# Gate chunks of an input projection in three passes, with S5 work and block states moved behind the levels

## Chip, cores and metric

One core of a Trainium2 chip runs the whole program. The metric is the device time of one execution in microseconds; lower is better.

## What is computed

One inference step of a decoder of two layers, for 256 prompt positions and 8 samples. Each layer normalizes x, projects it once to all inputs of four head groups (S5, HGRN2, GLA, RetNet) and their gates, runs the four, and projects the gated result back:

```python
for l in range(DEPTH):                       # mixer_layer, DEPTH = 2
    h = rmsnorm(x, p['norm_w'])
    proj = jnp.einsum('bld,dn->bln', h, p['w_in']).astype(f32)
    ...
    y_s5, s5_re, s5_im = s5_branch(s5_u, ...)
    o_hg, hg_new = gated_chunk_scan(split_heads(hg_q, HG_HEADS), ...)
    o_gla, gla_new = gated_chunk_scan(split_heads(gla_q, GLA_HEADS) * GLA_DK ** -0.5, ...)
    o_ret, ret_new = retention_chunk_scan(rq, rk, split_heads(ret_v, RET_HEADS), ret0.astype(f32))
    mix = jnp.concatenate([y_s5 * jax.nn.silu(s5_z), y_hg * jax.nn.silu(hg_z),
                           y_gla * jax.nn.silu(gla_z), y_ret * jax.nn.silu(ret_z)], axis=-1)
    x = x + jnp.einsum('bln,nd->bld', mix, p['w_out'].astype(f32))
```

All of it is float32: D = 1024, 264 columns (256 prompt positions and 8 samples).

## The kernel before

Activations lie transposed, channels on the 128 partitions and the 264 columns along the free dimension. The input projection is cut into NCH = 25 chunks of 128 output channels; each is a sum over KT = 8 tiles of h, so 8 program matmuls 128x128 by 128x264 (`product`, L571). The plain float32 matmul appears in the trace as two hardware matmuls. The order of the chunks is the list CHUNKS with the names C_F0 to C_U1, and behind these NP = 17 the NZ = 8 gate chunks, which ScalarE takes through SiLU into `zs`. Weights come through a ring of RING = 12 half chunks of 256 KB (`wring`), filled by SyncE's DMA queue six chunks ahead; a slot is free when TensorE has used it.

Every engine has its program written out by hand, and engines wait for each other with semaphores. TensorE's program puts the small products of the branches between the chunks: behind C_I0 and the next four chunks one of five `level`s of HGRN2 and GLA (masked block products, whose operands VectorE rescales from level to level); the transposes of values and keys (`turn`, copied back by ScalarE's `turned`); the rotary product (`rotate`), the `diagonal`, the `block_states`, of which VectorE forms the running states (`carry`); the retention scores (`ret_scores`), which VectorE multiplies with the decays (`ret_decay`); and S5: `s5_turn` and `s5_response` make the transposed input matrix and the response within a chunk of four positions, `s5_inputs` the scan's inputs, VectorE's `s5_scan` scans them, `s5_outputs` makes y, and `s5_gelu` and a tanh of ScalarE follow. Products of the branches share five PSUM banks `wk`, chunks take three others, `pr`, in turn.

Behind the last gate chunk come the head means of RetNet (`ret_means`), the six head norms (`head_norms`), the S5 gate (`glu_gate`) and the output projection. Its first two chunks are plain (`project_out_plain`, L860), the other six take three passes over parts rounded to fp32r (`project_out`, L880):

```python
for p, (w, a) in enumerate(((w_hi, a_hi), (w_hi, a_lo), (w_lo, a_hi))):
    mm = nc.tensor.matmul(ring_bank(layer, i)[:, 0:TT], w[:, j % WSLOTS, n, :], a[:, k, :], ...
```

The high parts are ScalarE's rounding copies (`high_part`, L969; `high_operand`, L975), the low parts VectorE's differences (`low_part`, L1598; `low_operand`, L1593); for three chunks GpSimd's DMA queue makes them (`split_weights`). Behind the last gate chunk ScalarE loads the table of logarithms (`use_logs`), negates one high part (`negated_high`, L1083) and takes the norms' logarithms (L1141).

## Time and profile before

| | us |
|---|---|
| median of three runs | 336.71 (336.07 to 336.92) |
| the profiled execution | 337.35 |
| its span in the trace | 335.5 |
| TensorE matmuls busy | 318.3 (95%) |
| VectorE busy | 218.7 (65%) |
| ScalarE busy | 100.8 (30%) |
| GpSimd busy | 43.1 (13%) |
| mean granted clock of TensorE | 0.985 of full speed |

All rows come from the profiled execution. PE is TensorE's matmul, PEld its weight load, DVE VectorE, ACT ScalarE, POOL GpSimd, SP SyncE. A busy share says how long an engine had an instruction in work, not that it sets the end. The chain of waits is followed back from the last instruction to what released it, and so names the work that does set the end; starts and lengths there are of pieces without a gap. Matmuls overlap in the pipe, so a piece's length over its count is the spacing, and the mean duration of one is longer.

### The profile page before, as it was taken

To read this page: it belongs to the slowest core of one execution; us is meant where nothing else is said; L and a number is where in the kernel's file an instruction comes from. 1 tells how busy PE (TensorE), PEld (TensorE's weight loads), DVE (VectorE), ACT (ScalarE), POOL (GpSimd) and SP (SyncE) were. 2 spreads that over 40 slices of the span, in tenths; PEclk is the share of its full clock that TensorE was granted. 3 is DMA by queue.
4 is the path that set the end of the run, shared out by engine and by line. 5 is a ranking of instruction groups with operands and counts; after the bars stand their busy time and mean duration, and the time that the engine had idled before them with its cause. 6 is when DMAs were issued, how large, how long until landed. Compare 5 with 4: busy or idle time off the path is not lost.

```text
span 335.5 us, 7013 instructions
## 1 busy us (share of the span) xinstructions
PE 318.3 (95%) x2854; PEld 270.9 (81%) x2854; DVE 218.7 (65%) x493; ACT 100.8 (30%) x206; POOL 43.1 (13%) x81
## 2 busy tenths in 40 slices
PE   4999998999999999899999999999999999989991
PEld 3788887878888897788988888878888889878990
DVE  3489499956625984858659546674643588586644
ACT  5242200150430011495215500124222010169421
POOL 3004850006000000233000000000500000022000
PEclk9699999999999999999999999999999999999998
DMA  7988722232543522789936573232346162498803
GB/s 274 289 279 298 278 91 98 69 122 74 154 120 87 182 76 65 262 109 268 400 122 185 164 244 96 93 96 91 108 128 180 23 187 69 102 276 153 251 3 129
DMA packets 43601, 52.83 MB, mean 157 GB/s; under 512 B 21040, under 2 KB 22640, under 8 KB 43568
## 3 DMA queue, kind: packets, MB, share of 16 engines
q1 hardware_dynamic: 40400, 45.71, 43.6%
q0 software_dynamic: 1728, 6.29, 8.4%
q10 hardware_dynamic: 1440, 0.37, 0.5%
q8 instruction: 23, 0.38, 0.4%
q14 instruction: 10, 0.08, 0.1%
HBM read 47.31 MB, written 4.72 MB: 155 GB/s over the span
## 4 chain that ended last, share of the span: by engine, by line
PE 83%; DVE 6%; ACT 4%; DMA 4%; issue 1%; POOL 0%; DVEq 0%; POOLq 0%
PE pr L571 47%; PE pr L880 9%; PE pr L592 3%; DMA w_lo<-in_w_out 3%; PE wk L701 2%; PE pr L860 2%; PE wk L672 2%; PE wk L778 2%; DVE att L1445 1%; PE wk L716 1%; PE wk L705 1%; DMA parm<-in_par 1%; PE wk L654 1%; PE wk L770 1%; PE wk L629 1%; PE wk L641 1%
## 5 line engine op out<-in xcount | busy, mean ns | idle before, releaser
L571 PE MATMUL pr<-h,wring 128*128 128x264 f32 x736 | 171.6, 389 | 0.0
L571 PEld LDWEIGHTS pr<-h,wring 128*128 128x128 f32 x736 | 137.2, 190 | 25.0 <-issue 1.5
L880 PE MATMUL pr<-a_hi,w_hi 128*128 128x264 f32 x96 | 27.7, 289 | 0.6 <-DMA w_lo<-in_w_out 0.6
L880 PE MATMUL pr<-a_hi,w_lo 128*128 128x264 f32 x96 | 27.2, 283 | 0.0
L880 PE MATMUL pr<-a_lo,w_hi 128*128 128x264 f32 x96 | 27.2, 283 | 0.0
L1070 ACT ACTIVATE zs<-pr 128x264 f32<-128x264 f32 x16 | 6.2, 390 | 68.6 <-PE pr L571 65.7
L999 ACT ACTIVATE v<-pr 128x264 f32<-128x264 f32 x12 | 4.7, 388 | 47.3 <-PE pr L571 47.3
L880 PEld LDWEIGHTS pr<-a_hi,w_hi 128*128 128x128 f32 x96 | 18.1, 188 | 0.9 <-DVE x L1603 0.8
L1445 DVE COPY_PREDICATED att<-masks,wk 128x512 f32<-128x512 int32 x20 | 17.7, 954 | 1.0
L880 PEld LDWEIGHTS pr<-a_lo,w_hi 128*128 128x128 f32 x96 | 18.1, 188 | 0.1
L880 PEld LDWEIGHTS pr<-a_hi,w_lo 128*128 128x128 f32 x96 | 18.0, 188 | 0.0
L983 ACT ACTIVATE h<-x 128x264 f32<-128x264 f32 x24 | 9.4, 420 | 26.7 <-DVE x L1603 24.6
L1764 POOL DMA_DIRECT2D w_hi<-in_w_out x6 | 3.5, 593 | 107.3 <-PE wk L790 99.3
L1164 DVE SCALAR_TENSOR_TENSOR h<-x,parm,u 128x264 f32<-128x264 f32 x24 | 10.0, 489 | 8.7 <-ACT u L962 8.7
L592 PE MATMUL pr<-zs,wring 128*128 128x264 f32 x32 | 10.6, 487 | 4.4 <-DVE zs L1170 4.4
L860 PE MATMUL pr<-zs,wring 128*128 128x264 f32 x64 | 14.6, 386 | 0.0
L701 PEld LDWEIGHTS wk<-qe,k 64*128 64x128 f32 x160 | 10.5, 187 | 4.4 <-issue 2.8
L1742 POOL COPY f<-eb 128x24 f32<-128x24 f32 x2 | 0.4, 203 | 106.0 <-DVE kd L1484 80.1
L860 PEld LDWEIGHTS pr<-zs,wring 128*128 128x128 f32 x64 | 12.2, 190 | 2.1
L701 PE MATMUL wk<-qe,k 64*128 64x64 f32 x160 | 12.2, 270 | 0.9 <-DVE qe L1434 0.9
L592 PEld LDWEIGHTS pr<-zs,wring 128*128 128x128 f32 x32 | 7.6, 242 | 6.3 <-issue 4.6
L1603 DVE TENSOR_TENSOR x<-x,pr 128x264 f32<-128x264 f32 x16 | 6.7, 428 | 9.1 <-PE pr L880 9.0
(283 smaller groups left out, 504.4 us busy)
## 6 DMA issues: line engine op xcount, KB each, us to landing
wring<-in_w_in SPq DMA_DIRECT2D x100, 256.0 KB, 3.2
wring<-in_w_out SPq DMA_DIRECT2D x20, 256.0 KB, 4.3
w_hi<-in_w_out POOLq DMA_DIRECT2D x6, 512.0 KB, 6.1
w_lo<-in_w_out POOLq DMA_DIRECT2D x6, 512.0 KB, 6.8
x<-in_xt SPq DMA_DIRECT2D x2, 528.0 KB, 4.7
out_y<-h SPq DMA_DIRECT2D x4, 264.0 KB, 2.1
ss<-in_hg_in SPq DMA_DIRECT2D x2, 512.0 KB, 4.0
qm<-sample_values SPq DMA_DIRECT2D x8, 128.0 KB, 3.2
```

The lines of the kernel that those rows point to most:

```text
L571: mm = nc.tensor.matmul(ring_bank(layer, i)[:, 0:TT], wring[:, slot, n, :], h[:, k, :], start=(k == 0), stop=(k == KT - 1))
L592: mm = nc.tensor.matmul(ring_bank(layer, C_F0)[:, 0:TT], wring[:, slot, n, :], xw[:, k, :], start=(k == 0), stop=(k == KT - 1))
L672: mm = nc.tensor.matmul(wk[rows, 4, a:a + 72], w[rows], data[rows], start=(k == 0), stop=(k == 2), skip_group_check=True)
L701: nc.tensor.matmul(wk[:, 2 * (n % 2) + r, a:a + 64], k3[rows, t, S], right[rows, t, T, :], start=True, stop=True)
L778: mm = nc.tensor.matmul(wk[rows, kind, TP * t + BL * b:TP * t + BL * b + BL], st, q, start=False, stop=(t == 1 and b == NB - 1), skip_grou ...
L860: mm = nc.tensor.matmul(ring_bank(layer, i)[:, 0:TT], wring[:, slots[2 * m + k // KH][0], k % KH, :], zs[:, k, :], start=(k == MIX_ORDER[0 ...
L880: mm = nc.tensor.matmul(ring_bank(layer, i)[:, 0:TT], w[:, j % WSLOTS, n, :], a[:, k, :], start=(first and n == 0 and p == 0), stop=(not f ...
L983: step(fn(h[:, k, :], x[:, k, :], ACT.Square), sq_ready)
L1070: step(fn(zs[:, i - NP, :], ring_bank(layer, i)[:, 0:TT], ACT.Silu), chunk_evac)
L1164: step(stt(out=h[:, k, :], in0=x[:, k, :], scalar=par(weights + k), in1=rstd, op0=ALU.mult, op1=ALU.mult), signal)
L1445: step(nc.vector.copy_predicated(out[:, :, part], mk, data[:, :, part]), lvl_used if g else None)
L1603: step(tt(x[:, m, :], x[:, m, :], ring_bank(layer, NCH + 8 + m)[:, 0:TT], ALU.add), out_used)
```

## The change

The eight gate chunks are computed as the output projection is: x_hi x g_hi, x_lo x g_hi and x_hi x g_lo, with fp32r operands. ScalarE makes g_hi (four half-chunk slots, three of which lie over k3 and eb) and x_hi, VectorE makes g_lo in place in the weight ring and x_lo in place in h. Since x_lo overwrites h, VectorE waits for the last of the 17 plain chunks first, and the first gate chunk takes its three passes one after the other.

The order of chunks changes: U0 and U1 come behind I1, the GLA values GV0 and GV1 behind RK. The S5 products, the rotary product, the transposes, the block states, the scores and the outputs are put behind other chunks, the scan is cut in two (`s5_scan`, `s5_scan_end`), the carry in halves, and the head means come ahead of the last gate chunk. SyncE's transfers of U rows, of the S5 block kernel and of sample values move with them. The diff in its core, first constants, SyncE and TensorE:

```diff
+GSLOTS = 4
...
-(C_F0, C_LR, C_F1, C_Q0, C_Q1, C_GQ, C_GK, C_I0, C_I1, C_GV0, C_GV1,
- C_RQ, C_RK, C_RV0, C_RV1, C_U0, C_U1) = range(NP)
-
-CHUNKS = [768, 2048, 896, 512, 640, 1536, 1664, 1024, 1152, 1792, 1920, 2320, 2448, 2576, 2704, 0, 128,
+(C_F0, C_LR, C_F1, C_Q0, C_Q1, C_GQ, C_GK, C_I0, C_I1, C_U0, C_U1,
+ C_RQ, C_RK, C_GV0, C_GV1, C_RV0, C_RV1) = range(NP)
+
+CHUNKS = [768, 2048, 896, 512, 640, 1536, 1664, 1024, 1152, 0, 128, 2320, 2448, 1792, 1920, 2576, 2704,
...
+        g_own = sb("g_own", KH, P, dt=F32R)
+        g_hi = [g_own[:, :, :]] + [over(f"g_hi{n + 1}", k3, 3, KH, P)[:, n, :, :] for n in range(3)]
+        g_lo = over("g_lo", wring, RING, KH, P)
+        x_hi = sb("x_hi", KT, TT, dt=F32R)
+        x_lo = over("x_lo", h, KT, TT)
...
-        BANK_TURN = list(range(USES))
+        BANK_TURN = list(range(NCH - 1)) + [NCH, NCH + 1, NCH - 1] + list(range(NCH + 2, USES))
...
-                    if i == NCH - 3:
+                    if i == C_U1 + RING // 2:
                         u_to_rows(layer)
-                    if i == NCH - 1:
+                    if i == NCH - 5:
...
+                    if i == NCH - 1:
                         sp.wait_ge(vs_out, 16 * (layer + 1))
                         sp.wait_ge(s5v_done, layer + 1)
                         for kind in range(3):
                             sample_values(layer, kind)
+                for i in range(KT):
...
+            def project_first_gate(layer):
...
+                pe.wait_ge(xhi_ready, layer * 2 + 2)
+                for k in range(KT):
+                    half, n = divmod(k, KH)
+                    if n == 0:
+                        pe.wait_ge(ghi_ready, layer * 2 * NZ + half + 1)
+                    nc.tensor.matmul(bank, g_hi[half][:, n, :], x_hi[:, k, :], start=(k == 0), stop=False)
...
+                    nc.tensor.matmul(bank, g_lo[:, gate_slot(layer, half), n, :], x_hi[:, k, :], start=False, stop=False)
+                for k in range(KT):
+                    half, n = divmod(k, KH)
+                    if n == 0:
+                        pe.wait_ge(xlo_ready, layer * 2 + half + 1)
+                    mm = nc.tensor.matmul(bank, g_hi[half][:, n, :], x_lo[:, k, :], start=False, stop=(k == KT - 1))
+                    if n == KH - 1:
+                        mm.then_inc(proj_done if half else half_done, 1)
...
+            def project_gate(layer, i):
...
+                for half in range(2):
+                    j = 2 * (i - NP) + half
+                    pe.wait_ge(glo_ready, layer * 2 * NZ + j + 1)
+                    hi, slot = g_hi[j % GSLOTS], gate_slot(layer, j)
+                    for n in range(KH):
+                        k = KH * half + n
+                        nc.tensor.matmul(bank, hi[:, n, :], x_hi[:, k, :], start=(k == 0), stop=False)
+                        nc.tensor.matmul(bank, hi[:, n, :], x_lo[:, k, :], start=False, stop=False)
+                        mm = nc.tensor.matmul(bank, g_lo[:, slot, n, :], x_hi[:, k, :], start=False, stop=(k == KT - 1))
+                    mm.then_inc(proj_done if half else half_done, 1)
...
             def diagonal(layer):
...
-                pe.wait_ge(lvl_used, layer * NL + NL)
+                pe.wait_ge(s5v_used, layer + 1)
...
             def gated_outputs(layer, kind):
...
-                pe.wait_ge(s5v_used, layer + 1)
-                pe.wait_ge(lvl_used, layer * NL + NL)
+                pe.wait_ge(attr_ready, layer + 1)
...
+                    elif i < NP:
+                        project(layer, i)
+                    elif i == NP:
+                        project_first_gate(layer)
                     else:
-                        project(layer, i)
+                        project_gate(layer, i)
...
-                    if i == C_GV1:
+                    if i == C_RK:
...
-                        turn(layer, 0, [v[:, t, P * b:P * b + P] for b in range(2) for t in range(2)])
-                    if i == C_RQ:
-                        chunk_out(pe, layer, C_GV1)
-                        turn(layer, 1, [v[:, 2 + t, P * b:P * b + P] for b in range(2) for t in range(2)])
-                    if i == C_RK:
+                        turn(layer, 4, [v[:, t, P * b:P * b + P] for b in range(2) for t in range(2)])
                         pe.wait_ge(op_ready, (layer + 1) * (NL + 1))
+                        pe.wait_ge(lvl_used, layer * NL + NL - 1)
                         turn(layer, 2, [k3[:, t, 0:P] for t in range(3)])
                         turn(layer, 3, [k3[:, t, P:TP] for t in range(3)])
+                    if i == C_GV0:
+                        s5_turn(layer)
+                        rotate(layer)
+                        s5_response(layer)
+                    if i == C_GV1:
+                        s5_inputs(layer)
                     if i == C_RV0:
-                        rotate(layer)
+                        chunk_out(pe, layer, C_GV1)
+                        pe.wait_ge(resp_read, layer + 1)
+                        turn(layer, 4, [v[:, 2 + t, P * b:P * b + P] for b in range(2) for t in range(2)])
                         diagonal(layer)
                     if i == C_RV1:
                         block_states(layer)
-                    if i == C_U0:
+                    if i == NP:
                         chunk_out(pe, layer, C_RV1)
+                        pe.wait_ge(tr_evac, layer * 6 + 4)
                         turn(layer, 4, [v[:, 4 + t, P * b:P * b + P] for b in range(2) for t in range(2)])
-                    if i == C_U1:
+                    if i == NP + 1:
+                        s5_outputs(layer, 0)
+                    if i == NP + 2:
+                        s5_outputs(layer, 1)
+                    if i == NP + 3:
+                        ret_scores(layer)
                         pe.wait_ge(rqm_ready, layer + 1)
-                        turn(layer, 5, [kd[:, P * b:P * b + P] for b in range(2)])
-                    if i == NP:
-                        ret_scores(layer)
-                    if i == NP + 1:
-                        s5_turn(layer)
-                        s5_response(layer)
-                    if i == NP + 2:
-                        s5_inputs(layer)
-                    if i == NCH - 3:
-                        s5_outputs(layer, 0)
+                        pe.wait_ge(y_evac, layer * 2 + 2)
+                        turn(layer, 4, [kd[:, P * b:P * b + P] for b in range(2)])
+                    if i == NP + 4:
                         gated_outputs(layer, 0)
-                        s5_outputs(layer, 1)
                         gated_outputs(layer, 1)
-                ret_outputs(layer)
-                sample_outputs(layer, 0)
-                sample_outputs(layer, 1)
-                project(layer, NCH - 1)
-                ret_means(layer)
+                        ret_outputs(layer)
+                    if i == NP + 5:
+                        sample_outputs(layer, 0)
+                        sample_outputs(layer, 1)
+                    if i == NP + 6:
+                        ret_means(layer)
+                project_gate(layer, NCH - 1)
                 head_norms(layer)
```

Then ScalarE (`input_high` on) and VectorE (`input_low` on):

```diff
+            def input_high(layer):
...
+                for half in (slice(0, KH), slice(KH, KT)):
+                    step(fn(x_hi[:, half, :], h[:, half, :], ACT.Copy), xhi_ready)
+
+            def gate_high(layer, i):
+
+                for j in (2 * (i - NP), 2 * (i - NP) + 1):
...
+                        act.wait_ge(*((proj_done, layer * NCH + i - 1) if j % 2 else (half_done, layer * (NCH + KT) + i - 1)))
+                    step(fn(g_hi[j % GSLOTS], wring[:, slot, :, :], ACT.Copy), ghi_ready)
...
                 evac(layer, C_GV0, v[:, 2, :])
+                s5_turned(layer)
+                use_silu()
+                act.wait_ge(angles_ready, layer + 1)
+                sines(sinc, cosc)
+                input_high(layer)
                 evac(layer, C_GV1, v[:, 3, :])
-                turned(layer, 0, vt[:, :, 0:2, :])
...
+                gate_high(layer, NP)
                 evac(layer, C_RV0, v[:, 4, :])
+                turned(layer, 3, 4, vt[:, :, 2:4, :])
+                gate_high(layer, NP + 1)
                 evac(layer, C_RV1, v[:, 5, :])
...
+                silu(layer, NP)
+                gate_high(layer, NP + 2)
+                turned(layer, 4, 4, vt[:, :, 4:6, :])
+                silu(layer, NP + 1)
+                gate_high(layer, NP + 3)
+                s5_evac(layer, 0)
+                silu(layer, NP + 2)
+                gate_high(layer, NP + 4)
+                s5_evac(layer, 1)
+                silu(layer, NP + 3)
+                gate_high(layer, NP + 5)
+                turned(layer, 5, 4, krt[:, :, :])
+                act.wait_ge(tin_ready, layer + 1)
+                step(fn(yt2, yt2, ACT.Tanh, scale=GELU_C), tanh_ready)
+                silu(layer, NP + 4)
+                gate_high(layer, NP + 6)
+                act.wait_ge(yb_ready, layer + 1)
+                y_to_rows(act, layer, 1)
+                silu(layer, NP + 5)
+                gate_high(layer, NP + 7)
+                silu(layer, NP + 6)
+                silu(layer, NP + 7)
...
+            def input_low(layer):
+                dve.wait_ge(proj_done, layer * NCH + NP)
+                for n, half in enumerate((slice(0, KH), slice(KH, KT))):
+                    dve.wait_ge(xhi_ready, layer * 2 + n + 1)
+                    step(tt(x_lo[:, half, :], h[:, half, :], x_hi[:, half, :].bitcast(F32), ALU.subtract), xlo_ready)
...
+            def gate_low(layer, i):
+
+                for j in (2 * (i - NP), 2 * (i - NP) + 1):
+                    dve.wait_ge(ghi_ready, layer * 2 * NZ + j + 1)
+                    slot = gate_slot(layer, j)
+                    step(tt(g_lo[:, slot, :, :], wring[:, slot, :, :], g_hi[j % GSLOTS].bitcast(F32), ALU.subtract), glo_ready)
...
+            def s5_scan_end(layer):
...
-            def carry(layer):
...
-                for b in range(NB):
+                for b in blocks:
...
+                s5_chunk_angles(layer)
                 rotary(layer)
+                s5_within(layer)
+                gate_low(layer, NP)
+                s5_scan(layer)
+                gate_low(layer, NP + 1)
                 diagonal(layer)
-                carry(layer)
-                s5_chunk_angles(layer)
+                input_low(layer)
+                s5_scan_end(layer)
+                gate_low(layer, NP + 2)
+                carry(layer, range(0, NB // 2))
+                gate_low(layer, NP + 3)
+                carry(layer, range(NB // 2, NB))
+                gate_low(layer, NP + 4)
+                s5_gelu(layer)
+                s5_gelu_end(layer)
                 ret_decay(layer)
-                s5_within(layer)
-                s5_scan(layer)
+                gate_low(layer, NP + 5)
                 sample_states(layer)
-                s5_gelu(layer)
+                gate_low(layer, NP + 6)
                 gather_outputs(layer, 0)
-                s5_gelu_end(layer)
                 gather_outputs(layer, 1)
+                gate_low(layer, NP + 7)
                 gather_outputs(layer, 2)
                 gather_samples(layer)
```

What this does to the order, at three places. First TensorE, layer 0, from chunk RV1 (the first row) on (block states L730 and L735, transposes L716). Before:

```order
L571 MATMUL pr<-h,wring 128x264 x8
L730 MATMUL wk<-tok 64x64 x16
L735 MATMUL wk<-tok 32x64 x16
L730 MATMUL wk<-tok 64x64 x16
L735 MATMUL wk<-tok 32x64 x16
L571 MATMUL pr<-h,wring 128x264 x8
L716 MATMUL wk<-cs,v 128x128 x4
L571 MATMUL pr<-h,wring 128x264 x8
L716 MATMUL wk<-cs,kd 128x128 x2
```

and now (block states L779 and L784, the first gate chunk in its three passes L598, L603, L608, then transposes):

```order
L584 MATMUL pr<-h,wring 128x264 x8
L779 MATMUL wk<-tok 64x64 x16
L784 MATMUL wk<-tok 32x64 x16
L779 MATMUL wk<-tok 64x64 x16
L784 MATMUL wk<-tok 32x64 x16
L598 MATMUL pr<-x_hi,g_own 128x264 x4
L598 MATMUL pr<-x_hi,g_hi_49 128x264 x4
L603 MATMUL pr<-x_hi,g_lo 128x264 x8
L608 MATMUL pr<-x_lo,g_own 128x264 x4
L608 MATMUL pr<-x_lo,g_hi_49 128x264 x4
L766 MATMUL wk<-cs,v 128x128 x4
```

The block states stay behind RV1; the first gate chunk now follows at once, its x_lo products last; behind these transposes come the second gate chunk and the S5 outputs.

Second VectorE, layer 0, from the diagonal's product on (first row). Before, the carry (L1470, L1467) and the S5 angles follow, then the retention decays:

```order
L1453 TENSOR_TENSOR v<-v,wk 128x2x256 x2
L1470 COPY s<-wk 128x3x64
L1467 SCALAR_TENSOR_TENSOR s<-s,tsum,wk 128x64 x21
L1245 TENSOR_TENSOR lev<-turn,cs 128x512
L1247 TENSOR_SCALAR lev<-lev 128x512
L1249 TENSOR_TENSOR sinc<-lev 128x512
L1250 TENSOR_SCALAR lev<-lev 128x512
L1252 TENSOR_SCALAR lev<-lev 128x512
L1254 TENSOR_TENSOR cosc<-lev 128x512
L1489 TENSOR_TENSOR gates<-wk,cs 128x4x256
```

and now the low parts of h, then the end of the scan, then the low parts of the third gate chunk:

```order
L1560 TENSOR_TENSOR v<-v,wk 128x2x256 x2
L1267 TENSOR_TENSOR x_lo<-h,x_hi 128x1056 x2
L1482 SCALAR_TENSOR_TENSOR lev<-lev 128x512
L1483 SCALAR_TENSOR_TENSOR lev<-lev 128x512
L1485 TENSOR_TENSOR lev<-lev,cosc 128x512
L1486 TENSOR_TENSOR lev<-lev,sinc 128x512
L1488 TENSOR_TENSOR sr<-lev 128x8x63
L1489 TENSOR_TENSOR s5f<-lev 128x8
L1491 TENSOR_TENSOR lev<-lev,sinc 128x512
L1492 TENSOR_TENSOR lev<-lev,cosc 128x512
L1494 TENSOR_TENSOR si<-lev 128x8x63
L1495 TENSOR_TENSOR s5f<-lev 128x8
```

The scan's end stands right behind the low parts of h, and the carry behind it.

Third VectorE again, from the second half of the carry to the retention decays (L1596, L1597), which stood right behind the S5 angles before:

```order
L1574 SCALAR_TENSOR_TENSOR s<-s,tsum,wk 128x64 x12
L1274 TENSOR_TENSOR g_lo<-wring,g_own 128x512
L1274 TENSOR_TENSOR g_lo<-wring,g_hi_49 128x512
L1637 TENSOR_TENSOR lev<-lev 128x576
L1639 TENSOR_SCALAR lev<-lev 128x576
L1641 TENSOR_TENSOR lev<-lev 128x576
L1646 SCALAR_TENSOR_TENSOR lev<-lev 128x576
L1596 TENSOR_TENSOR gates<-wk,cs 128x4x256
L1597 TENSOR_TENSOR gates<-wk,cs 128x4x128
L1274 TENSOR_TENSOR g_lo<-wring,g_hi_50 128x512
L1274 TENSOR_TENSOR g_lo<-wring,g_hi_51 128x512
```

Ahead of the decays now stand the fifth gate chunk's low parts and the whole of the gelu (L1637 to L1646), whose last row waits for ScalarE's tanh.

## Rows read from the trace of the kernel before

**Rows 1.** The page: busy time, share of the span and instructions by engine.

```profile
PE 318.3 (95%) x2854; PEld 270.9 (81%) x2854; DVE 218.7 (65%) x493; ACT 100.8 (30%) x206; POOL 43.1 (13%) x81
```

**Rows 2.** Chain that ended last, layer 0: start us, length us, work, count.

```profile
57.80 0.59 PE wk L716 x4
...
67.68 0.39 ACT ke L999
...
69.10 3.56 PE pr L571 x16
...
78.81 0.42 PE wk L730 x32
...
80.44 3.76 PE pr L571 x16
84.19 0.44 PE wk L716 x4
...
88.41 3.56 PE pr L571 x16
...
93.48 3.76 PE pr L571 x16
...
107.05 10.88 PE pr L571 x48
117.93 1.65 PE wk L672 x48
...
126.48 3.76 PE pr L571 x16
...
134.71 3.77 PE pr L571 x16
```

**Rows 3.** Behind layer 0's last gate chunk: TensorE's timeline, then the same chain.

```profile
138.31 1.05 PE L832 MATMUL pr<-v,cs 128*128 128x264 f32 x4
139.20 1.50 PE L841 MATMUL pr<-lev,cs 128*128 128x264 f32 x6
...
140.21 1.06 ACT w_lo L1083
...
141.60 0.73 PE pr L841 x2
```

**Rows 4.** Three passes: chain, layer 1; a stretch (length, PE, PEld, DVE, ACT, POOL, clock).

```profile
309.63 17.44 PE pr L880 x144
...
160.00:170.00 10.00, 10.00 (x85) 10.00 (x84) 6.08 (x14) 2.31 (x5) 0.00 (x0) 1.00 1.01 379
```

**Rows 5.** ScalarE's high part; VectorE's low parts and dearest 128x512 (busy us, mean ns).

```profile
L969 ACT ACTIVATE w_hi<-wring x12: 614/615/617, 155.8 to 319.7; 128x512 fp32r<-128x512 f32 x12
...
L1598 DVE TENSOR_TENSOR w_lo<-wring,w_hi 128x512 fp32r<-128x512 f32 x12 | 7.8, 689 | 1.7 <-ACT w_hi L969 1.4
L1593 DVE TENSOR_TENSOR a_lo<-zs,a_hi 128x1056 fp32r<-128x1056 f32 x4 | 5.0, 1300 | 1.4 <-ACT a_hi L975 1.4
L1500 DVE TENSOR_TENSOR ss<-ss,qm 128x512 f32<-128x512 f32 x8 | 8.2, 1094 | 0.1
```

**Rows 6.** Tanh; stretches of scan's end, sample states; sum of carry, decay, gelu, gelu end.

```profile
127.15 0.68 ACT L1128 ACTIVATE lev<-lev 128x576 f32<-128x576 f32 x1 [2.84 <-DVE lev L1534]
...
111.15:117.80 6.65, 6.65 (x31) 5.45 (x29) 6.48 (x11) 0.47 (x2) 0.00 (x0) 1.00 0.68 222
118.70:125.10 6.40, 6.40 (x186) 6.20 (x184) 6.35 (x6) 0.82 (x2) 0.00 (x0) 1.00 0.18 62
...
sum 9.82, PE 9.82 PEld 8.62 DVE 9.39 ACT 1.50 POOL 1.95; mean PE 2.46 PEld 2.16 DVE 2.35 ACT 0.38 POOL 0.49
```

**Rows 7.** SyncE's DMA queue, layer 0: start us, length us, transfer, count.

```profile
110.71 6.29 SPq L447 DMA_DIRECT2D qm<-sample_values  x12
```

**Rows 8.** The start: TensorE's timeline (idle before); a stretch with clock 0.50.

```profile
8.75 5.62 PE L592 MATMUL pr<-zs,wring 128*128 128x264 f32 x12 [4.36 <-DVE zs L1170]
...
9.00:12.00 3.00, 3.00 (x8) 2.25 (x9) 2.48 (x7) 0.39 (x1) 0.00 (x0) 0.50 1.02 355
```

More of the change, by code:

```diff
@@ L399, in ring_slot, with gate_use, gate_slot @@
             return ring_use(layer, j) % RING
+        def gate_use(layer, j):
+            return layer * 2 * RCH + 2 * NP + j
+        def gate_slot(layer, j):
+            return gate_use(layer, j) % RING
         def part_ready(eng, n, k):
@@ L521, in _ @@
                         sp.dma_start(wg, w_glu[layer]).then_inc(wg_in, 16)
-                for i in range(KT):
-                    if not PLAIN <= i < PLAIN + BY_DMA:
-                        chunk(w_out[layer, i])
-                    if i == 0:
+                    if i == NCH - 1:
                         sp.wait_ge(vs_out, 16 * (layer + 1))
@@ L529, in _ @@
                             sample_values(layer, kind)
+                for i in range(KT):
+                    if not PLAIN <= i < PLAIN + BY_DMA:
+                        chunk(w_out[layer, i])
                     if i == 3:
@@ L623, in s5_turn @@
                 pe.wait_ge(bb_ready, layer + 1)
-                pe.wait_ge(attr_ready, layer + 1)
+                pe.wait_ge(lvl_used, layer * NL + NL)
                 for n, src in enumerate((bb_re, bb_im)):
@@ L648, in s5_inputs @@
                 pe.wait_ge(gtr_evac, layer * 2 + 2)
+                pe.wait_ge(r2_used, layer + 1)
                 for n in range(2):
@@ L662, in s5_outputs @@
                     pe.wait_ge(tmat_in, 16 * 8 * (layer + 1))
+                    pe.wait_ge(tr_evac, layer * 6 + 5)
                 if n:
@@ L742, in rotate @@
                 chunk_out(pe, layer, C_RK)
-                pe.wait_ge(lvl_used, layer * NL + NL)
+                pe.wait_ge(tr_evac, layer * 6 + 3)
                 for n in range(2):
@@ L782, in ret_outputs @@
             def ret_outputs(layer):
+                pe.wait_ge(attr_ready, layer + 1)
+                pe.wait_ge(tr_evac, layer * 6 + 6)
                 heads = [slice(0, 64), slice(64, 128)]
@@ L1106, in _ @@
                 evac(layer, C_I1, v[:, 1, :])
[L1107 to L1115 removed]
+                s5_in_rows(layer, C_U0, 0)
@@ L1453, in diagonal, with carry @@
                     step(tt(dst, dst, wk[:, 0:2, TP * kind:TP * kind + TP], ALU.mult), diag_used if kind else None)
-            def carry(layer):
+            def carry(layer, blocks):
                 dve.wait_ge(kv_done, layer + 1)
```

86 lines of the change are left out of this document (42 added, 44 removed).

## The prediction

> **What bounds the kernel now.** I read the busy shares first, then the chain of waits that ended last, in order of time, then the groups of instructions of ScalarE and VectorE, and at last single stretches by engine. The reader is to see in the busy shares that TensorE is busy nearly throughout and VectorE two thirds of the time [rows 1]. The chain shows what that means for the part that is changed: from the end of one chunk to the end of the next it is TensorE's own work, without a gap of note, up to the end of the last gate chunk at 138.5 us in layer 0; waits on ScalarE come into it before one chunk (67.68) and behind the last (140.21) [rows 2, 3]. So in the input stage a microsecond less of TensorE's work is a microsecond less of time, as long as the engines that feed it keep up.
>
> **What a gate chunk costs.** The eight gate chunks of layer 0 stand in the chain with 3.56, then 3.76 (three of that length, one row shown first and one last of them), three together in 10.88, and 3.77 at the end [rows 2]: 3.56 + 3 x 3.76 + 10.88 + 3.77 = 29.5 us; layer 1 repeats this. A chunk is 16 hardware matmuls; it takes 3.56 behind a product on the whole array (69.10, behind transposes) and 3.76 behind one on a part of it (80.44, behind the block states), so such a change costs 0.2. The output projection runs the three-pass form already: 144 such matmuls in 17.44 us, 0.121 each [rows 4]. A gate chunk becomes 24 of them, 2.91. Four of the eight follow work on a part of the array (the first, behind the block states; the third and fourth, behind S5 outputs; the seventh, behind the sample outputs): 8 x 2.91 + 4 x 0.2 = 24.1. That is **-5.4 us a layer**.
>
> One rule speaks against it. In the output projection TensorE and its weight load are both busy for all of a 10.00 us stretch, with 85 matmuls and 84 loads in it [rows 4], so at this very shape the loads lie beside the matmuls. The Trainium skill, TensorE: Matmul & The Clock Gate, Part 3 (What overlaps and what doesn't), says that a weight load overlaps with matmuls in flight only when it goes to another row group, which full 128-row weights never do. By that rule three passes would pay three loads in the open and the sum would come out as rival 3, 365.1 instead of 330.1; the trace disagrees.
>
> **The moved TensorE work.** Ahead of RK, two groups of four transposes leave (0.59 each [rows 2]), and the two chunks behind them then follow a level product instead (2 x 0.2 back): -0.8. Behind RK, TensorE needs 1.42 us until the next chunk (67.68 to 69.10), since the second group of three transposes waits for ScalarE's copies of RK and of the first group [rows 2]; with two banks more this becomes 10 transposes at 0.11 (four take 0.44): -0.3. The four of the GLA values come back behind RV0: +0.44. The four plain chunks behind RK cost the same as before. Together **-0.7**. The two head means take 0.89 behind the last chunk now, from 138.31 to 139.20 [rows 3]; they move ahead of the last gate chunk: **+0.9** there. They free nothing behind it: TensorE's next head norm starts at 141.60, when ScalarE has done the last SiLU, a table load, a negated copy of 1.06 and a first logarithm [rows 3], and all that still hangs on the last gate chunk. So the stretch behind that chunk stays as long as it is, and only idles more.
>
> **The feeding engines.** ScalarE gets 16 high parts a layer, 0.6 us each [rows 5], plus two copies of h. It was busy 30% of the span [rows 1], and a high part may start when the gate chunk two before is done, some 3 us ahead of need. I cost it at nothing: TensorE's other chunk hides it, and without that cover it would be 1.2 a chunk.
>
> VectorE is tighter. I count from the end of RV1, t = 0, because the low part of h overwrites h and so cannot start before. TensorE alone would do the block states 1.6 (78.81 to 80.44 [rows 2]), the first gate chunk 3.1, four transposes 0.44, the second gate chunk 2.9, and stand at the first S5 outputs at t = 8.1. VectorE, in its new order: two low parts of h 2.6 (1.30 each, as for the operand of the output projection [rows 5]), then the end of the scan 6.65 [rows 6]. Its s_ready comes at t = 9.2. **TensorE waits 1.1.** It goes on: S5 outputs 1.65, third gate chunk 3.1, S5 outputs 1.65, fourth 3.1, scores 1.5 (88.41 + 3.56 to 93.48 [rows 2]), two transposes 0.2, fifth 2.9, at t = 23.3, and there the gated outputs now wait for attr_ready, as they share banks with the scores. VectorE from 9.3: the low parts of a chunk are 1.3 (7.8 for twelve, so 0.65 each in a pair [rows 5]), of three chunks 3.9; carry, gelu, gelu end and decay 9.8 in all; and about 1.0 of waiting for a tanh of 0.7 [rows 6], which stands on ScalarE behind the copy of the transposed keys (t = 20.9). attr_ready comes at t = 24.1. **TensorE waits 0.8.** Then TensorE has work: gated outputs 5.25 (117.93 to 126.48 less two S5 outputs), sixth gate chunk 2.9, retention and sample outputs 4.5 (130.24 to 134.71 [rows 2]), seventh 3.1, and needs the gathered outputs at t = 39.8. VectorE does two low parts 1.3, sample states 6.4 [rows 6], two low parts 1.3, two gathers, the last low parts once ScalarE has them (37), and the last gathers by about 39. No wait, by less than 1 us. The third chunk's low parts are ready 0.2 before TensorE wants them, the fourth's about 1.
>
> So two waits, **+1.9 a layer**. What is queued behind VectorE's wait for the end of RV1 is just this: the scan's end, and through it both waits.
>
> SyncE and GpSimd. The U rows go out at the end of U1 and are used behind the fourth chunk after it, formerly the third. The sample values are issued behind the load of the last gate chunk, from t = 9, twelve in 6.3 us [rows 7], landed before t = 20 and wanted at 25.5. GpSimd's loads of output weights start when the retention outputs do, earlier than now. I cost these at nothing: weights come six chunks ahead, and a late sample value would first eat 5 us of spare time.
>
> **The sum.** -5.4 - 0.7 + 0.9 + 1.9 = -3.3 us a layer, -6.6 for both. The profiled execution took 337.35 (span 335.5), so 330.75; the median of the three runs, 336.71, is 0.64 below it, so **330.1**. A measurement of this kernel can tell about 0.3% from no change, 1 us.
>
> **Bounds of what is not shown.** No row has VectorE subtract in place in the weight ring while TensorE reads its neighbours. From below, nothing waits: both waits gone, -5.2 a layer, 326.3. From above, the dearest pass of VectorE over 128x512 takes 1094 ns [rows 5]. I take 0.65, since the output projection's low parts read the same ring in the same shape and type; they differ only in where they write.
>
> **Rivals.**
> 1. VectorE becomes the bound. Ahead of attr_ready it has 6 low parts and the two of h, in all 10.1 times 512 elements. At 0.8 us for 512 instead of 0.65 this is +1.5 a layer, 333.1. It decides between faster and slower at 0.98, where 10.1 x 0.33 = 3.3 eats the whole gain; at 1.09 it is -3.3 + 4.4 = +1.1 a layer, **338.9, slower than before**. For: in my schedule VectorE has hardly a gap over 24 us. Against: the twelve low parts of the output projection agree at 689 ns. Chance 0.15 that it ends above 332.5, and 0.04 more that it is slower than before.
> 2. VectorE has more room than I count (the tanh comes sooner, the scan's end takes less): one wait or none, 326.3 to 328. Chance 0.10.
> 3. The change does not do what it says, since loads come into the open when the weights sit in several tiles: at the plain matmul's 0.2225 (3.56 / 16) a gate chunk is 24 x 0.2225 = 5.3, the eight with their changes 43.5 instead of 29.5, and with -0.7 + 0.9 and no wait on VectorE the kernel takes 28.4 more, **365.1**. It decides at 148 ns a matmul (8 x 24 x 0.148 + 0.8 = 29.3, where nothing is left), against the 121 of the rows. Chance 0.02, as all rows at this shape speak against it. The Trainium skill's rule above would end here.
> 4. The clock. Behind the last gate chunk TensorE idles 0.9 now (140.70 to 141.60 [rows 3]) and would idle 1.8. In the output projection behind it the granted clock is 1.00, 2.4 GHz [rows 4]; after 4.36 of idle at the start it was 0.50, 1.2 GHz, and 12 matmuls took 5.62 instead of 2.67 [rows 8], 3 us lost. Once a layer that would eat the gain: 336.1, within a microsecond of before. 1.8 is nearer to 0.9 than to 4.36. Chance 0.03.
> 5. The gain is given back in the output projection, whose last weights come by transfers that start behind the same SiLU. I expect this to shift with it. Chance of no change 0.04.
>
> **How the numbers follow.** My forecast, 328 to 332.5, has 0.62. Of rival 1's 0.15, up to 334 takes about half. The range from 326.2 to 334.0 holds the forecast, rival 2 and that half, and leaves out 0.2 (the other half, rival 1's slow end, and rivals 3 to 5). Faster by over 0.3%: 0.62 + 0.10 + 0.15 = 0.87; same 0.07 (rivals 4 and 5); slower 0.06 (0.04 from the dear end of rival 1, 0.02 from rival 3).
>
> **What would show it.** Three-pass gate matmuls 0.121 apart and a chunk of 2.9 to 3.1; low parts near 0.65; TensorE idle about 1.1 ahead of the first S5 outputs, released by VectorE's scan, and 0.8 ahead of the first gated outputs, released by the decay product; no idle of note ahead of gate chunks; 3.1 us from the end of the last gate chunk to the fourth head norm, as now. It is wrong if gate chunks wait for low parts, if the clock falls behind the last chunk, or if that last stretch changes.

## The result, and the profile after

The changed kernel takes 332.89 us, the median of five runs (332.13 to 334.31), against 336.71 of the kernel before beside it: a ratio of 0.9904, 95% interval 0.9887 to 0.9920. The sign is as forecast and the time lies in the range, but of the 6.6 us forecast only about half came: 3.8 by the medians, 3.2 by the ratio (2.7 to 3.8 by its interval).

The profiled execution took 332.89 us (span 331.1). Its page, busy time by engine, beside [rows 1]:

```profile
PE 307.8 (93%) x2982; PEld 269.4 (81%) x2982; DVE 247.4 (75%) x529; ACT 121.2 (37%) x242; POOL 44.9 (14%) x81
```

The stretch of a layer in which everything of the change lies runs from the first level's products to the first product of the output projection. One line for each layer: start and end, length, busy time of TensorE, its weight load, VectorE, ScalarE and GpSimd, then the clock. Of the kernel before:

```profile
39.35:144.82 105.47, 103.11 (x1110) 86.52 (x1110) 74.14 (x159) 23.95 (x56) 15.32 (x32) 1.00 0.40 118
197.82:302.34 104.52, 103.04 (x1109) 86.52 (x1109) 66.24 (x132) 23.95 (x56) 8.06 (x16) 1.00 0.42 122
```

and of the changed one:

```profile
38.17:141.99 103.82, 98.36 (x1173) 86.11 (x1173) 88.54 (x177) 34.13 (x74) 16.27 (x32) 1.00 0.39 120
195.18:297.97 102.79, 98.29 (x1173) 86.11 (x1173) 80.64 (x150) 34.13 (x74) 8.94 (x16) 1.00 0.43 127
```

A layer is 1.65 and 1.73 us shorter, where 3.3 was forecast. TensorE's busy time shrank by 4.75, and its idle time (length less busy) grew from 2.36 and 1.48 to 5.46 and 4.50, by 3.1 and 3.0. The rest of the span's difference (335.5 to 331.1) is 1.2 at the start, where 12 products of the first chunk took 4.76 here against 5.62 [rows 8], and -0.2 between the layers. Those products are the same work in both kernels and took 4.45 to 5.62 in the profiles of the runs below as well, whatever the edit, so the 1.2 does not belong to the change.

Where TensorE idles is in its timeline, layer 0 (start, length, line, work, count; in brackets the idle time ahead and who ended it), beside [rows 2, 3]:

```profile
84.78 0.60 PE L766 MATMUL wk<-cs,v 128*128 128x128 f32 x4
86.65 1.10 PE L738 MATMUL wk<-zs,cs 128*128 128x256 f32 x4 [1.27 <-issue]
...
96.73 0.60 PE L766 MATMUL wk<-cs,v 128*128 128x128 f32 x4
97.08 0.37 PE L623 MATMUL pr<-x_hi,g_hi 128*128 128x264 f32 x1
97.29 0.28 PE L624 MATMUL pr<-x_lo,g_hi 128*128 128x264 f32 x1
97.41 0.28 PE L625 MATMUL pr<-x_hi,g_lo 128*128 128x264 f32 x1
...
101.21 0.34 PE L727 MATMUL wk<-ub,tmat 64*64 64x72 f32 x4 [0.97 <-DVE si L1494]
...
102.85 0.39 PE L623 MATMUL pr<-x_hi,g_own 128*128 128x264 f32 x1
103.08 0.29 PE L624 MATMUL pr<-x_lo,g_own 128*128 128x264 f32 x1
103.20 0.28 PE L625 MATMUL pr<-x_hi,g_lo 128*128 128x264 f32 x1
...
105.96 0.34 PE L727 MATMUL wk<-ub,tmat 64*64 64x72 f32 x4
...
116.25 0.66 PE L817 MATMUL wk<-att,tok 128*64 128x128 f32 x8 [0.62 <-DVE gates L1597]
...
135.49 1.50 PE L890 MATMUL pr<-lev,cs 128*128 128x264 f32 x6
138.77 1.60 PE L890 MATMUL pr<-lev,cs 128*128 128x264 f32 x6 [1.79 <-ACT qm L1232]
```

The reader is to see four idle times. Two were forecast: 0.97 ahead of the first S5 outputs (1.1) and 0.62 ahead of the gated outputs (0.8). The 1.79 behind the last gate chunk is the 0.9 of before plus the head means that moved away, as forecast. The first, 1.27 ahead of the diagonal products, was not. Its row names no releaser; `diagonal` waits for s5v_used, VectorE's last reading of the scan's inputs, and in layer 1 the waits list has that release by name:

```profile
PE wk L727 <- DVE si L1494: 1.9, 2, 1.0
PE wk L738 <- issue: 1.3, 1, 1.3
PE wk L817 <- DVE gates L1597: 1.2, 2, 0.6
PE wk L738 <- DVE s5n L1470: 1.1, 1, 1.1
```

The products of three passes start 0.12 apart, as forecast (97.29 to 97.41). The second one of a chunk comes 0.21 to 0.32 behind the first, and ahead of work on a part of the array the next product starts 0.2 behind the last: the chunk from 102.85 to 105.96 takes 3.11, and the eight take 3.0 to 3.2 each from start to start, waits left out. Behind work on the whole array that first gap is no loss: the four transposes ahead of the chunk at 97.08 take 0.35 (from 96.73), where ahead of a plain chunk they take 0.44 [rows 2], so the gap only lies on the other side of the chunk's first row.

VectorE's timeline shows why it is late for the diagonal products:

```profile
78.48 0.69 DVE L1448 COPY resp<-wk 16x512 f32<-16x512 f32 x1
79.21 1.66 DVE L1452 TENSOR_TENSOR resp<-resp,skip 16x128 f32<-16x128 f32 x2
80.90 1.42 DVE L1274 TENSOR_TENSOR g_lo<-wring,g_own 128x512 fp32r<-128x512 f32 x1
82.25 1.53 DVE L1274 TENSOR_TENSOR g_lo<-wring,g_hi 128x512 fp32r<-128x512 f32 x1
83.80 0.69 DVE L1464 TENSOR_TENSOR lev<-wk,cosc 128x512 f32<-128x512 f32 x1
...
86.21 0.34 DVE L1470 TENSOR_TENSOR s5n<-s5t,wk 128x64 f32<-128x64 f32 x2
...
92.17 2.43 DVE L1267 TENSOR_TENSOR x_lo<-h,x_hi 128x1056 fp32r<-128x1056 f32 x2 [1.91 <-PE pr L584]
...
104.85 1.28 DVE L1274 TENSOR_TENSOR g_lo<-wring,g_hi 128x512 fp32r<-128x512 f32 x2
...
113.70 0.76 DVE L1646 SCALAR_TENSOR_TENSOR lev<-lev 128x576 f32<-128x576 f32 x1 [1.52 <-ACT lev L1218]
```

and GpSimd's, in the same moments:

```profile
78.63 4.59 POOL L1874 TENSOR_TENSOR ss<-ss,f 128x512 f32<-128x512 f32 x4
```

The first two low parts take 1.42 and 1.53 us, where a pair later takes 1.28 in all (104.85). All slow instructions start within the 4.59 us in which GpSimd multiplies the sample states by their decays. By itself that is a coincidence in time; the runs below test it.

### The profile page after: what moved, and what is told of

It reads as the page before. It is cut to its first block, busy times and chain, and to the rows that moved or that the text cites. A ratio compares the mean times of both kernels' runs of the same rounds, so it can differ in the third digit from the quotient of the medians.

```text
span 331.1 us, 7371 instructions
## 1 busy us (share of the span) xinstructions
PE 307.8 (93%) x2982; PEld 269.4 (81%) x2982; DVE 247.4 (75%) x529; ACT 121.2 (37%) x242; POOL 44.9 (14%) x81
## 4 chain that ended last, share of the span: by engine, by line
PE 72%; DVE 16%; ACT 4%; DMA 4%; issue 2%; POOL 0%; DVEq 0%; POOLq 0%
PE pr L584 28%; PE pr L929 9%; PE pr L623 3%; PE pr L624 3%; PE pr L625 3%; DMA w_lo<-in_w_out 3%; PE pr L645 3%; PE wk L756 2%; PE pr L909 2%; PE wk L727 2%; PE wk L825 2%; DVE att L1552 1%; DVE x_lo L1267 1%; PE wk L760 1%; DMA parm<-in_par 1%
## 5 line engine op out<-in xcount | busy, mean ns | idle before, releaser
L584 PE MATMUL pr<-h,wring 128*128 128x264 f32 x480 | 112.3, 390 | 0.0
L584 PEld LDWEIGHTS pr<-h,wring 128*128 128x128 f32 x480 | 89.6, 190 | 17.4 <-issue 1.5
L625 PE MATMUL pr<-x_hi,g_lo 128*128 128x264 f32 x112 | 31.7, 283 | 0.0
L623 PE MATMUL pr<-x_hi,g_hi 128*128 128x264 f32 x88 | 26.1, 297 | 0.0
L624 PE MATMUL pr<-x_lo,g_hi 128*128 128x264 f32 x88 | 25.0, 285 | 0.0
L625 PEld LDWEIGHTS pr<-x_hi,g_lo 128*128 128x128 f32 x112 | 21.1, 188 | 0.0
L1274 DVE TENSOR_TENSOR g_lo<-wring,g_hi 128x512 fp32r<-128x512 f32 x24 | 17.4, 754 | 3.2 <-ACT g_hi L1053 3.2
L623 PEld LDWEIGHTS pr<-x_hi,g_hi 128*128 128x128 f32 x88 | 16.6, 189 | 0.3
L624 PEld LDWEIGHTS pr<-x_lo,g_hi 128*128 128x128 f32 x88 | 16.6, 188 | 0.1
L909 PE MATMUL pr<-zs,wring 128*128 128x264 f32 x64 | 14.6, 386 | 0.0
```

The costliest lines, as they stand in the source:

```text
L584: mm = nc.tensor.matmul(ring_bank(layer, i)[:, 0:TT], wring[:, slot, n, :], h[:, k, :], start=(k == 0), stop=(k == KT - 1))
L623: nc.tensor.matmul(bank, hi[:, n, :], x_hi[:, k, :], start=(k == 0), stop=False)
L624: nc.tensor.matmul(bank, hi[:, n, :], x_lo[:, k, :], start=False, stop=False)
L625: mm = nc.tensor.matmul(bank, g_lo[:, slot, n, :], x_hi[:, k, :], start=False, stop=(k == KT - 1))
L909: mm = nc.tensor.matmul(ring_bank(layer, i)[:, 0:TT], wring[:, slots[2 * m + k // KH][0], k % KH, :], zs[:, k, :], start=(k == MIX_ORDER[0 ...
L1274: step(tt(g_lo[:, slot, :, :], wring[:, slot, :, :], g_hi[j % GSLOTS].bitcast(F32), ALU.subtract), glo_ready)
```

## The experiments

Every run is set beside the kernel before, five rounds each. The stretches are those above, by the start of the same instructions.

| kernel | us (median) | ratio to before, 95% | stretch, layer 0 and 1 |
|---|---|---|---|
| changed | 332.89 | 0.9904 [0.9887, 0.9920] | 103.82, 102.79 |
| three passes undone | 337.25 | 1.0019 [1.0008, 1.0030] | 105.84, 104.88 |
| decays later | 329.19 | 0.9785 [0.9763, 0.9807] | 102.39, 101.44 |
| recurrences first | 331.37 | 0.9849 [0.9825, 0.9872] | 102.84, 101.77 |
| retention decay first | 330.52 | 0.9823 [0.9799, 0.9847] | 103.21, 102.11 |
| these three edits | 327.36 | 0.9737 [0.9714, 0.9760] | 101.28, 100.32 |
| scan inputs first | 330.04 | 0.9816 [0.9789, 0.9843] | 102.40, 101.45 |
| scan inputs, recurrences, retention decay first | 326.62 | 0.9706 [0.9679, 0.9734] | 100.61, 99.70 |

**The three passes undone.** TensorE's loop calls `project` for all gate chunks, and the calls of the four helpers go:

```diff
-                    elif i == NP:
-                        project_first_gate(layer)
                     else:
-                        project_gate(layer, i)
+                        project(layer, i)
...
-                gate_high(layer, NP)
...
-                gate_low(layer, NP)
...
-                input_low(layer)
```

> The three passes undone: the changed kernel's order of chunks and S5 work, its buffers and waits, but the gate chunks as plain products, with none of the four kinds of high and low parts on ScalarE and VectorE. Theory: the new order alone gains nothing, and the whole gain comes from the passes. A plain chunk took 3.69 us where a chunk in three passes takes 3.1 with its change of pace at either end, so 8 of them cost 4.7 us a layer more; the waits ahead of the diagonal products (1.27) and of the first S5 outputs (0.95) go, since VectorE has none of the low parts: +2.5 a layer, 337.9 us, 0.3% above the kernel before (ratio 1.003). Rival, by the terms of the forecast: the order alone gains 0.7 a layer of TensorE time and has no wait of its own beyond the 0.6 ahead of the gated outputs, so that it comes to 336.5 or less (ratio under 1.000). Of the change of pace: a plain chunk behind S5 outputs or transposes should begin without the gap of 0.1 us at either end, if that gap belongs to the change between the two kinds of products.

The same rows as above, of this kernel:

```profile
38.48:144.32 105.84, 103.16 (x1110) 86.28 (x1109) 75.15 (x159) 24.02 (x56) 15.87 (x32) 1.00 0.41 118
197.60:302.48 104.88, 103.08 (x1109) 86.28 (x1109) 67.19 (x132) 24.02 (x56) 8.51 (x16) 1.00 0.43 125
```

So the new order by itself is 0.36 us a layer slower than the kernel before, next to nothing of it in TensorE's busy time (103.16 against 103.11). From here to the changed kernel, the passes take 4.8 off TensorE's busy time and put 2.7 to 2.8 on its idle time. None of the three waits for VectorE is here, the 0.62 included, so all three come with the passes.

The 4.8 is less than the passes save. A product lasts 0.28 us in the rows and the next one starts 0.12 behind it, so ahead of a wait the end of the last product counts as busy, which otherwise lies beside its successor. TensorE's rows around the second gate chunk, in this kernel:

```profile
96.22 0.60 PE L766 MATMUL wk<-cs,v 128*128 128x128 f32 x4
96.66 3.73 PE L584 MATMUL pr<-h,wring 128*128 128x264 f32 x16
100.31 0.34 PE L727 MATMUL wk<-ub,tmat 64*64 64x72 f32 x4
```

and in the last kernel of the table, where nothing waits here (24 products from 95.19 on, first one shown):

```profile
94.83 0.60 PE L766 MATMUL wk<-cs,v 128*128 128x128 f32 x4
95.19 0.37 PE L623 MATMUL pr<-x_hi,g_hi 128*128 128x264 f32 x1
...
98.28 0.34 PE L727 MATMUL wk<-ub,tmat 64*64 64x72 f32 x4
```

From the transposes to the S5 outputs it is 4.09 against 3.45, 0.64 less; between two S5 outputs a plain chunk takes 3.76 (101.96 to 105.72) against 3.11, 0.65 less. Eight times 0.65 is 5.2, and that is also the difference of the two kernels' stretches (105.84 and 104.88 against 100.61 and 99.70). So a chunk of three passes loses at its ends what a plain one loses: about 0.1 at each end that meets work on a part of the array, nothing beside work on the whole array (a plain chunk takes 3.56, 3.65 and 3.76 with none, one and two such ends). The time, 337.25, lies between the two expectations (337.9, and 336.5 or less); what decides is the ratio, whose interval lies just above 1: the order alone gains nothing.

**GpSimd's decays later.**

```diff
                 sample_gates(layer)
+                pool.wait_ge(s5v_used, layer + 1)
                 for n in range(4):
                     decay_sample_state(layer, n)
```

> The one edit: GpSimd waits for the end of VectorE's S5 scan inputs before it multiplies the sample states by their decays. Theory: in the changed kernel these four products (4.59 us a layer) run beside VectorE's additions to resp (1.66 us for two, where 0.59 before) and its first two low parts (2.95 us for two, where the later pairs take 1.28), and that is what makes TensorE wait 1.27 us a layer ahead of the diagonal products. Then here the additions are back at 0.6 us and the first two low parts at 1.3, the wait ahead of the diagonal products is gone, and the time falls by about 2.5 us to 330.4 (ratio to the kernel before 0.983). The four products now begin beside the second pair of low parts, which should be the slow ones (2.5 to 3 us); VectorE has 1.9 us of idle time right behind. Rival: the first low parts are slow because they write into the ring while it is being loaded, or because they are the first of their kind: then they stay at 1.4 to 1.5 us each wherever GpSimd works, the wait stays, and the time stays at 332.9 (0.990).

VectorE's timeline in this run, then GpSimd's:

```profile
79.06 0.59 DVE L1452 TENSOR_TENSOR resp<-resp,skip 16x128 f32<-16x128 f32 x2
79.86 0.69 DVE L1274 TENSOR_TENSOR g_lo<-wring,g_own 128x512 fp32r<-128x512 f32 x1 [0.21 <-ACT g_own L1053]
80.47 0.68 DVE L1274 TENSOR_TENSOR g_lo<-wring,g_hi 128x512 fp32r<-128x512 f32 x1
...
83.97 0.69 DVE L1474 TENSOR_TENSOR lev<-lev 128x512 f32<-128x512 f32 x1
84.58 1.53 DVE L1475 TENSOR_TENSOR lev<-lev 128x512 f32<-128x512 f32 x1
86.41 2.59 DVE L1274 TENSOR_TENSOR g_lo<-wring,g_hi 128x512 fp32r<-128x512 f32 x2 [0.31 <-ACT g_hi L1053]
```

```profile
84.08 5.83 POOL L1874 TENSOR_TENSOR ss<-ss,f 128x512 f32<-128x512 f32 x4 [5.67 <-DVE s5n L1470]
```

The slowness went with GpSimd. The additions to resp and the first low parts are back at their own times, the second pair of low parts takes 2.59 and a product of the scan (L1475) 1.53. The wait ahead of the diagonal products is gone, and the stretches shrank by 1.43 and 1.35. The rival, that the first low parts are slow of themselves, falls. (The time fell by 3.7, more than two stretches: ahead of layer 1 a wait of TensorE for a transfer of output weights, 0.8 us in the changed kernel's profile, is not in this one. It is 0 to 1.6 in the profiles here. It is also missing with the retention decay first and with these three edits; what sets it was not tried, so stretches are compared.)

**Scan inputs first.** The other way to part the two: GpSimd stays, VectorE changes its order.

```diff
-                gate_low(layer, NP)
                 s5_scan(layer)
+                gate_low(layer, NP)
                 gate_low(layer, NP + 1)
```

> The one edit: on VectorE the S5 scan's inputs run ahead of the first pair of low parts; GpSimd's decays stay where the changed kernel has them. So the decays now run beside products that read PSUM on one side. Theory: only an instruction with both inputs in SBUF waits for GpSimd's. Then the additions to resp are slow as in the changed kernel (1.66 us), the four products that read PSUM take 0.68 us each with GpSimd's decays beside them, the first pair of low parts behind them takes 1.3 us again, the scan's inputs are done near 83.7 us, ahead of TensorE at 85.4, and the wait ahead of the diagonal products is gone: 1.27 a layer, 330.4 (ratio 0.981). Rival: VectorE is slow beside GpSimd whatever it reads: then these products take about 1.4 us each and the wait stays or grows, 332.9 (0.990) or more.

VectorE's timeline, then GpSimd's:

```profile
80.12 1.66 DVE L1452 TENSOR_TENSOR resp<-resp,skip 16x128 f32<-16x128 f32 x2
82.14 0.69 DVE L1464 TENSOR_TENSOR lev<-wk,cosc 128x512 f32<-128x512 f32 x1 [0.35 <-PE wk L708]
82.75 0.68 DVE L1465 TENSOR_TENSOR lev<-wk,sinc 128x512 f32<-128x512 f32 x1
...
86.13 0.68 DVE L1274 TENSOR_TENSOR g_lo<-wring,g_own 128x512 fp32r<-128x512 f32 x1
```

```profile
79.55 4.14 POOL L1874 TENSOR_TENSOR ss<-ss,f 128x512 f32<-128x512 f32 x4
```

GpSimd works from 79.55 to 83.69. The additions, with both inputs in SBUF, are slow as before; the scan's products, which read `wk` in PSUM on one side, take their 0.68 beside it. The stretches are those of the run with the later decays (102.40, 101.45).

**Recurrences first.** `s5_scan_end` is cut behind its two recurrences, and these (`s5_scans`) stand ahead of the low part of the input:

```diff
                 diagonal(layer)
+                s5_scans(layer)
                 input_low(layer)
                 s5_scan_end(layer)
```

> The one edit: VectorE's two recurrences of the S5 scan (2.42 us) run ahead of the low part of the input, in the 1.91 us in which VectorE now waits for the last plain chunk. Theory: what TensorE waits for ahead of the first S5 outputs (0.95 us a layer) is VectorE's scan, held up behind the low part of the input. The low part then ends 0.5 us later than now, which its first reader, over 1 us behind it, does not feel; the scan ends 1.9 us earlier; the wait is gone, and the time falls by 1.9 us to 331.0 (ratio 0.985). Rival: the first gate chunk's last pass now waits for the low part of the input, or the wait ahead of the gated outputs grows by as much as the other shrinks: 332.9 (0.990), or up to 1 us more.

The wait of 0.97 is gone in both layers, the 0.62 ahead of the gated outputs stays at 0.6, and the stretches shrank by 0.98 and 1.02. The median is 331.4 instead of 331.0.

**Retention decay first.**

```diff
                 s5_gelu(layer)
+                ret_decay(layer)
                 s5_gelu_end(layer)
-                ret_decay(layer)
```

> The one edit: VectorE multiplies the retention scores by their decays ahead of the end of the S5 gelu, so that it does not wait for ScalarE's tanh first. Theory: TensorE's 0.62 us a layer ahead of the gated outputs is VectorE's 1.5 us of waiting for that tanh. The scores are there at 112.3 us and their product takes 1.8 us, so it ends near 114.2 instead of 116.2, and TensorE is at the place at 115.6: the wait is gone, and the time falls by 1.2 us to 331.7 (ratio 0.987). Rival: the sample states, which follow on VectorE and are not earlier than now, become the wait ahead of the sample outputs, and the time stays at 332.9 (0.990).

The wait is gone, and the stretches shrank by 0.61 and 0.68. The sample states end earlier too (122.4 instead of 123.7), since the retention decays now fill the 1.5 us in which VectorE waited for the tanh, so the rival falls. The time fell by more than expected (330.5 against 331.7); in this profile, too, the wait for the output weights is missing.

**All three, and the two ways to combine them.**

> The three edits together: GpSimd's decays behind the S5 scan's inputs, VectorE's recurrences ahead of the low part of the input, retention decays ahead of the end of the gelu. In each run with one of them the stretch of a layer from the first level to the head means shrank by just the wait that went (1.4, 1.0 and 0.65 us). Theory: three separate waits, so the gains add: 3.05 a layer, less some 0.25, since VectorE is slowed beside GpSimd (a product of the scan and the second pair of low parts) and then has only 0.3 us left ahead of the low part of the input, where the recurrences want 2.4: 332.9 less 5.6 = 327.3 (ratio 0.972). Rival: the sample states, which hang on a load and on VectorE behind all this, end as late as now (123.7 us) and become the wait ahead of the sample outputs, which TensorE now reaches 3 us sooner: half of the sum or less, 329.5 or more.

> As the run with all three edits, but with the S5 scan's inputs ahead of the first low parts on VectorE in place of the later decays on GpSimd. Theory: what makes the wait ahead of the diagonal products is that the scan's inputs stand behind instructions that GpSimd slows, so that either cure will do; this one leaves VectorE about 1 us more ahead of the recurrences (GpSimd slows only the additions to resp), so the waits ahead of the first S5 outputs are gone altogether: 3.05 a layer, 326.8 (ratio 0.970), as fast as the run with all three or up to 0.5 us faster. Rival: the first pair of low parts, now later, holds up VectorE's second pair and the diagonal's evacuation, and it is slower than that run by more than 0.5 us.

327.36 and 326.62, as the stretches of the single edits had it in sum (327.3 and 326.8). With the later decays 0.6 us a layer is left (101.28 against 100.61), mostly TensorE waiting for the low part of the input: the first gate chunk takes 3.50 from start to start instead of 3.02, the second 3.23 instead of 3.09. With the scan's inputs first nothing is left of the three waits, as this kernel's rows show:

```profile
37.76:138.37 100.61, 97.97 (x1173) 86.08 (x1173) 86.92 (x177) 34.13 (x74) 15.84 (x32) 1.00 0.42 124
191.73:291.43 99.70, 97.91 (x1173) 86.08 (x1173) 78.98 (x150) 34.14 (x74) 8.48 (x16) 1.00 0.45 131
```

TensorE's idle time, 2.64 and 1.79, is that of the order with plain chunks (2.68 and 1.80), and its busy time is 5.2 below it (97.97 against 103.16). The same 1173 matmuls are busy for 98.36 in the changed kernel: the 0.4 between are the ends of products ahead of its three waits. This version beats both kernels: 4.8 us a layer below the one before.

## Why the prediction was wrong by half

Its sum for a layer against what the runs showed:

| step | forecast | measured | from |
|---|---|---|---|
| gate chunks in three passes, TensorE's work | -5.4 | -5.2 | passes undone against the last kernel, in which TensorE has none of the three waits |
| new order with the head means (-0.7 + 0.9) | +0.2 | +0.4 | before against passes undone |
| wait ahead of the diagonal products | none | +1.4 | stretches, gone with either cure |
| wait ahead of the first S5 outputs | +1.1 | +1.0 | stretches, gone with the recurrences first |
| wait ahead of the gated outputs | +0.8 | +0.6 | stretches, gone with the retention decay first |
| sum | -3.3 | -1.8 (stretch: -1.65, -1.73) | |

**The step that failed** is the one on VectorE. It counted from the end of RV1 on, since the low part of the input cannot start before, and took what stands ahead of that as done in time; and it cost GpSimd at nothing, by its transfers alone. But the change had put two pairs of low parts ahead of the end of RV1, the first of them in front of the scan's inputs, for which the diagonal products now wait, and it did so in the 4 us in which GpSimd does its decays. That is a third wait, which the sum had at nothing: 1.4 us a layer, nearly all that is missing. In the kernel before, VectorE had spent over half of those 4 us waiting, and its next work, the carry, reads `wk` in PSUM and kept its 0.23 an instruction (4.87 for 21), as later in the changed kernel (2.76 for 12), so nothing slow showed there:

```profile
80.55 0.36 DVE L1470 COPY s<-wk 128x192 f32<-128x192 f32 x1 [2.70 <-PE wk L735]
80.94 4.87 DVE L1467 SCALAR_TENSOR_TENSOR s<-s,tsum,wk 128x64 f32<-128x64 f32 x21
```

```profile
78.40 4.04 POOL L1756 TENSOR_TENSOR ss<-ss,f 128x512 f32<-128x512 f32 x4
```

The price of a low part, 0.65, was right for all but the pairs beside GpSimd; the upper bound of 1094 ns an instruction was passed there (1.42 and 1.53).

**Off by little** were the other terms. By starts the eight plain gate chunks of the new order take 29.4 and those of three passes 5.2 less, 24.2, where 24.1 was forecast and 5.4 less. The order cost 0.4 in place of 0.2, and the two waits on the list were 0.3 shorter together.

**Luck.** That the time lies within the stated range is no sign that the sum was right: at 332.89 it is above the forecast of 328 to 332.5, in the part of the range that was kept for low parts dear throughout, which they were not. And of the 4.4 us between the two profiles 1.2 are from the start, which is none of the change's doing.

**Right** were the pace of 0.12, the two waits, their releasers and nearly their sizes, the length of 3.1 us from the last gate chunk to the fourth head norm (135.6 to 138.77), ScalarE's high parts at no cost, and the sample values (twelve transfers from 100.70 on, formerly from 110.71 [rows 7]), for which TensorE did not wait. The bound from below, 326.3 with nothing waiting, is where the last experiment arrived (326.6).

**The rivals.** VectorE did become what TensorE waits for, but by the order of its work and by GpSimd, not by slower low parts throughout; the change stayed on the fast side. More room on VectorE (one wait or none): no, there were three. Loads in the open (365.1): no, at 0.12 a product. The clock: 1.00 in both stretches, with 1.79 of idle time in them. Given back in the output projection: 0.2 at most, as between the stretches and behind the second one 53.00 and 33.16 us of the kernel before became 53.19 and 33.13.

## What to carry to other kernels

Count a feeding engine's schedule from the first instruction that the change adds to it, not from the place where its known wait lies; what stands in front of an old signal delays that signal. When work moves on VectorE, look at what GpSimd does in the same microseconds, and which of VectorE's instructions there read SBUF twice. Then take the waits one by one: three reorderings of a few lines each took 3.1 to 3.2 us more off a layer, where the change itself had taken 1.7. And read what work costs from the start times of rows, or from a run without waits: by busy time the passes save 4.8 us a layer, by start times 5.2.

## What was not expected of the hardware

VectorE and GpSimd slowed each other, and only for some instructions. Beside GpSimd's products of 128x512 from SBUF, VectorE's instructions with both inputs in SBUF took 1.66 instead of 0.59 (two additions of 16x128), 1.42 and 1.53 instead of about 0.65 (low parts), and 1.53 instead of 0.68 (a product), while products with one input in PSUM kept their 0.68. GpSimd paid as well: its four products took 4.04 in the kernel before, 4.14 beside the additions alone, 4.59 in the changed kernel and 5.83 behind the scan's inputs. The Trainium skill, SBUF — State Buffer, Who interferes with whom, has this as a rule: a VectorE instruction with two SBUF inputs contends with a GpSimd instruction that reads SBUF, since its second input comes through a read interface that the two engines share, and one with at most one SBUF input, outside the two-port modes, does not. The two runs that part the engines agree with it: the low part fell from 1.42 to 0.69 when GpSimd worked later, and the scan's products kept 0.68 when they stood beside GpSimd.

Why a chunk, plain or in three passes, loses 0.1 us at an end that meets work on a part of the array was not tried and stays open.
